# Merge and feed-forward in one stage, with the first six up projections taken on activations that lack the token's inverse root

### What is the reference?

```python
x = x + g_mix * rmsnorm(merge_branches(y_na, y_hy, gl, *out_params), norm_mix_post[layer])

h = modulate(rmsnorm(x, norm_ffn_pre[layer]), sh_ffn, sc_ffn)
x = x + g_ffn * rmsnorm(conv_ffn(h, *ffn_params), norm_ffn_post[layer])
...
def conv_ffn(h, w_up, conv_w, conv_b, w_down):
    u = dwconv(h @ w_up, conv_w, conv_b)      # three taps along the tokens
    a, val = jnp.split(u, 2, axis=-1)
    return (jax.nn.gelu(a) * val) @ w_down
```

### Which lines change?

The two phases become one block, without the clearing of semaphores and the start of a new block between them. x1 is multiplied by the norm's column (not by the inverse root) and split into raw_hi and raw_lo, with two extra columns that carry the shift. The first six of the 44 up projections run on these, three side by side while x1 is formed, then one by one. Their outputs are multiplied by the inverse root, the projected shift is added, and the product with the edge mask taken (`head`: two VectorE operations on 258 columns each). ffn_hi and ffn_lo are still formed, for chunks 6 to 43. The order of the weight splits on ScalarE changes at the start, the banks start at 2, and raw_lo lies where the gates were.

```diff
+    BANKS, FIRST_BANK = 8, 2
+    HEAD, SIDE_BY_SIDE, WHOLE_AT = 6, 3, 8
+    WIDE = LOCAL + 2
...
         @block.tensor
...
-            keep_warm(nc, core, acc[:, BANKS - 1, LOCAL:LOCAL + P], 5)
-            for n in range(KD):
-                pe.wait_ge(squared, KD + n + 1)
-                nc.tensor.matmul(ms[:, 1, 0:LOCAL], core.mean[:, :], sq_x1[:, n, :], start=(n == 0), stop=(n == KD - 1)).then_inc(ms_mm, 1)
-            keep_warm(nc, core, acc[:, BANKS - 1, LOCAL:LOCAL + P], 8)
+            keep_warm(nc, core, acc[:, OUTS - 1, WIDE:WIDE + P], 8)
+
+            pe.wait_ge(shift_lo_done, 1)
+            pe.wait_ge(ring.ready, base + SIDE_BY_SIDE)
+            for k in range(KD):
+                pe.wait_ge(raw_lo_done, k + 1)
+                for c in range(SIDE_BY_SIDE):
+                    last = raw_step(c, k)
+                    if k == KD - 1:
+                        last.then_inc(mm_done, 1)
+                if k:
+                    mean_square_x1(k - 1)
+            mean_square_x1(KD - 1)
+            for c in range(SIDE_BY_SIDE, N):
+                pe.wait_ge(ring.ready, base + c + 1)
...
+                if c >= BANKS:
+                    pe.wait_ge(conv_done, c - BANKS + 1)
+                for k in range(KD):
+                    if c == HEAD:
+                        pe.wait_ge(edged, k + 1)
+                    last = raw_step(c, k) if c < HEAD else step(c, k)
+                last.then_inc(mm_done, 1)
...
         @block.scalar
...
             for n in range(KD):
                 act.wait_ge(x1_done, n + 1)
+                nc.scalar.activation(raw_hi[:, n, 0:LOCAL], x1[:, n, :], ACT.Identity, scale=col[:, 0, n:n + 1]).then_inc(raw_hi_done, 1)
                 square(1, n, x1[:, n, :])
+                if n in (2, KD - 2):
+                    ring.split_hi(act, base + (S - 2 if n == 2 else S - 1))
             act.wait_ge(ms_whole, 1)
             nc.scalar.activation(rs[:, 1, :], rs[:, 1, :], ACT.Sqrt).then_inc(rooted, 1)
+            for c in range(SIDE_BY_SIDE):
+                shift_part(c)
             for n in range(KD):
                 act.wait_ge(normed, n + 1)
...
-            for c in range(S - 2, S):
-                ring.split_hi(act, base + c)
+                if n in (1, 3, 5, 7):
+                    ring.split_hi(act, base + S + n // 2)
+            later = {0: S + 4, 1: S + 5, 3: S + 6, 6: S + 7}
             for c in range(N):
                 act.wait_ge(mm_done, base + c + 1)
-                if 0 < c < N - 1:
+                if c in later:
+                    ring.split_hi(act, base + later[c])
+                if WHOLE_AT < c < N - 1:
                     ring.split_hi(act, base + c + S - 1)
+                if SIDE_BY_SIDE <= c < HEAD:
+                    shift_part(c)
                 if c >= 4:
                     act.wait_ge(hid_done, (c - 4) // 2 + 1)
+                if c < HEAD:
+                    act.wait_ge(headed, c + 1)
+                src = head_t[:, c % 2, 1:OWN + 1] if c < HEAD else acc[:, bank_of(c), 1:OWN + 1]
+                nc.scalar.activation(conv[:, c % 4, :], src, ACT.Identity, bias=vec_col("ff_b", c), scale=vec_col("ff_w1", c)).then_inc(centre, 1)
...
         @block.vector
...
+            def raw_low(n):
+                dve.wait_ge(raw_hi_done, n + 1)
+                stt(raw_lo[:, n, 0:LOCAL], x1[:, n, :], col[:, 0, n:n + 1], raw_hi[:, n, 0:LOCAL].bitcast(F32), ALU.mult, ALU.subtract).then_inc(raw_lo_done, 1)
+
+            spread(0)
+            spread(1)
+            for n in range(KD):
+                dve.wait_ge(scaled, n + 1)
+                tt(x1[:, n, :], x1[:, n, :], branch[:, n, :], ALU.add).then_inc(x1_done, 1)
+                spread(n + 2)
+                raw_low(n)
...
+            def head(c):
+                at = head_t[:, c % 2, :]
+                dve.wait_ge(shift_out, c + 1)
+                if c >= 2:
+                    dve.wait_ge(conv_done, c - 1)
+                tt(at, acc[:, bank_of(c), 0:LOCAL], rs[:, 1, :], ALU.mult).then_inc(head_step, 1)
+                dve.wait_ge(head_step, c + 1)
+                stt(at, at, w_shift[:, c:c + 1], edge_row[:, :], ALU.add, ALU.mult).then_inc(headed, 1)
...
+            dve.wait_ge(edges_set, 1)
+            head(0)
             for c in range(N):
+                if c + 1 < HEAD:
+                    head(c + 1)
+                o = conv[:, c % 4, :]
+                x = head_t[:, c % 2, :] if c < HEAD else acc[:, bank_of(c), :]
                 dve.wait_ge(centre, c + 1)
```

More of the change, by code:

```diff
@@ L1996, in merge_phase, with under @@
         ring = core.ring
[L1997 to L2003, removed]
+        S, mm_done, base, below = ring.slots, ring.used, KD, KD + N
+        def under(*tensors):
+            with ExitStack() as t:
+                return [t.enter_context(nc.sbuf_tensor(f"merge_{name}", shape, *dt or (F32,))) for name, shape, *dt in tensors]
+        w_raw, mix_hi, mix_lo, gated, mixed, sq, sq_x1, eps_ms = under(
+            ("w_raw", [P, RAW, KD, P]), ("mix_hi", [P, KD, LOCAL], F32R), ("mix_lo", [P, KD, LOCAL], F32R), ("gated", [P, 2, 2, LOCAL]),
+            ("mixed", [P, 2, LOCAL]), ("sq", [P, 2, LOCAL]), ("sq_x1", [P, KD, LOCAL]), ("eps_ms", [P, LOCAL]))
+        hid_hi, hid_lo = sb("hid_hi", [P, FF_CHUNKS, OWN], F32R), sb("hid_lo", [P, FF_CHUNKS, OWN], F32R)
+        conv, hid = sb("conv", [P, 4, OWN]), sb("hid", [P, 2, OWN])
+        out, sq_out = sb("out", [P, KD, OWN]), sb("sq_out", [P, KD, OWN])
+        out_rs, gain, head_t, w_shift = sb("out_rs", [P, OWN]), sb("gain", [P, KD]), sb("head_t", [P, 2, LOCAL]), sb("w_shift", [P, HEAD])
+        raw_hi, raw_lo = sb("raw_hi", [P, KD, WIDE], F32R), core.raw_lo
+        eps, table_ahead, edge_row = sb("eps", [P, 1]), sb("table_ahead", [P, 1]), sb("edge_row", [P, LOCAL])
+        branch, rs, col, x1 = core.branch, core.rs_mix, core.col, core.x1
         acc = ps("acc", [P, BANKS, BANK])
-        ms = ps("ms", [P, 2, BANK])
-        x1 = core.x1
+        ms = acc[:, OUTS:OUTS + 2, :]
         x_in = sem("x_in")
-        sq_x1, eps_ms = sb("sq_x1", [P, KD, LOCAL]), sb("eps_ms", [P, LOCAL])
         raw_in = [sem(f"raw_in{b}") for b in range(RAW)]
@@ L2012, in merge_phase @@
             sem(n) for n in ("cols", "first_mm", "gates_on", "mixed_done", "mix_hi_done", "mix_lo_done"))
-        evac, squared, ms_mm, eps_set, rooted, eps_ms_done, ms_whole, rs_done, scaled, x1_done = (
-            sem(n) for n in ("evac", "squared", "ms_mm", "eps_set", "rooted", "eps_ms_done", "ms_whole", "rs_done", "scaled", "x1_done"))
+        evac, squared, ms_mm, consts_set, rooted, eps_ms_done, ms_whole, rs_done, scaled, x1_done = (
+            sem(n) for n in ("evac", "squared", "ms_mm", "consts_set", "rooted", "eps_ms_done", "ms_whole", "rs_done", "scaled", "x1_done"))
+        shift_hi_done, shift_lo_done, raw_hi_done, raw_lo_done, edges_set = (
+            sem(n) for n in ("shift_hi_done", "shift_lo_done", "raw_hi_done", "raw_lo_done", "edges_set"))
+        shift_out, head_step, headed = sem("shift_out"), sem("head_step"), sem("headed")
+        normed, edged, act_hi_done, act_lo_done = (sem(n) for n in ("normed", "edged", "act_hi_done", "act_lo_done"))
+        centre, conv_step, conv_done, gelu_done, hid_done, hid_hi_done, hid_lo_done = (
+            sem(n) for n in ("centre", "conv_step", "conv_done", "gelu_done", "hid_done", "hid_hi_done", "hid_lo_done"))
+        out_mm, out_evac, out_squared, out_ms, out_rooted, out_rs_done, gained, out_scaled, final = (
+            sem(n) for n in ("out_mm", "out_evac", "out_squared", "out_ms", "out_rooted", "out_rs_done", "gained", "out_scaled", "final"))
+        pool_scaled, pool_final = sem("pool_scaled"), sem("pool_final")
+        mix_inverse, x1_whole = sem("mix_inverse"), sem("x1_whole")
         block_ctx = ExitStack()
@@ L2017, in merge_phase, with bank_of, finish @@
         parts = (core.y_na, core.y_hy)
+        vec_col = lambda name, c: vec[:, VEC[name] + c:VEC[name] + c + 1]
+        def bank_of(c):
+            return (FIRST_BANK + c) % BANKS
+        out_order = [bank_of(N + n) for n in range(KD)]
+        MS_BANK = out_order[0]
+        def finish(engine, ops, chunks, scaled, final):
+            engine.wait_ge(out_rs_done, 1)
+            engine.wait_ge(out_evac, KD)
+            engine.wait_ge(x1_whole, KD)
+            ops.tensor_tensor(out[:, chunks[0], :], out[:, chunks[0], :], out_rs[:, :], ALU.mult).then_inc(scaled, 1)
+            for n in chunks:
+                if n + 1 in chunks:
+                    ops.tensor_tensor(out[:, n + 1, :], out[:, n + 1, :], out_rs[:, :], ALU.mult).then_inc(scaled, 1)
+                engine.wait_ge(scaled, n - chunks[0] + 1)
+                ops.tensor_tensor(out[:, n, :], out[:, n, :], x1[:, n, 1:OWN + 1], ALU.add).then_inc(final, 1)
         @block.sync
@@ L2036, in _ @@
                 ring.load(sp, c, d["w_merge"][KD + c])
-            for c in range(S):
-                ring.load(sp, KD + c, d["w_up"][c])
```

(143 more changed lines are left out.)

158 lines of the change are left out of this document (28 added, 130 removed).

### Where does the old version spend its time?

How to read it: one execution, slowest core, us unless ns; L and a number is a source line. 1 busy time by engine, 2 the same in 40 slices (tenths; PEclk the granted TensorE clock), 3 DMA queues, 4 the chain that set the end, 5 groups by cost and what they waited for, 6 DMA issues and landing times. The chain is left out here.

```text
span 943.2 us, 13247 instructions; the slowest of 8 cores (927.9 to 943.2 us)
## 1 busy us (share of the span) xinstructions
PE 848.0 (90%) x5036; PEld 701.5 (74%) x5036; DVE 674.6 (72%) x1002; ACT 405.4 (43%) x674; POOL 402.7 (43%) x199
## 2 busy tenths in 40 slices
PE   3677999999999999998889989888988999999994
PEld 0255777777777566666689989767877999999994
DVE  4728687898985899999599678785623599966003
ACT  3536655556461423221153211355234655766332
POOL 2416402104020058787224311341334488987981
PEclk9958999999999999999999999999999999999997
DMA  7953112030102533315345987531722355555541
GB/s 209 315 177 90 44 47 78 23 101 33 58 30 71 204 117 98 96 47 152 136 174 172 273 239 224 179 121 44 273 73 106 114 183 174 180 184 187 187 156 45
DMA packets 53767, 127.67 MB, mean 135 GB/s; under 512 B 6185, under 2 KB 11953, under 8 KB 53704
## 3 DMA queue, kind: packets, MB, share of 16 engines
q1 hardware_dynamic: 44786, 105.21, 35.2%
q10 hardware_dynamic: 8918, 21.62, 7.3%
HBM read 119.00 MB, written 5.77 MB: 132 GB/s over the span
## 5 line engine op out<-in xcount | busy, mean ns | idle before, releaser
L1270 POOL TENSOR_TENSOR ring_w_lo<-ring_w_raw,ring_w_hi 128x1024 fp32r<-128x1024 f32 x74 | 180.9, 2459 | 82.6 <-ACT ring_w_hi L1265 81.5
L323 POOL TENSOR_TENSOR front_xsum<-front_xsum,front_sq 128x512 f32<-128x512 f32 (+1 forms) x35 | 47.0, 1343 | 176.9 <-ACT front_sq L510 173.0
L133 PE MATMUL front_bank<-front_act_hi,front_w_hi 128*128 128x512 f32 x256 | 111.9, 437 | 6.7 <-DVE front_act_lo L694 6.7
L1265 ACT ACTIVATE ring_w_hi<-ring_w_raw 128x1024 fp32r<-128x1024 f32 x74 | 77.9, 1055 | 61.2 <-DMA ring_w_raw<-in_w_down 31.6
L135 PE MATMUL front_bank<-front_act_hi,front_w_lo 128*128 128x512 f32 x256 | 102.4, 400 | 0.0
L133 PE MATMUL up_acc<-ffn_hi,ring_w_hi 128*128 128x258 f32 x352 | 100.3, 285 | 2.1 <-POOL ring_w_lo L1270 2.1
L134 PE MATMUL front_bank<-front_act_lo,front_w_hi 128*128 128x512 f32 x256 | 102.0, 398 | 0.0
L134 PE MATMUL up_acc<-ffn_lo,ring_w_hi 128*128 128x258 f32 x352 | 99.8, 283 | 0.0
L135 PE MATMUL up_acc<-ffn_hi,ring_w_lo 128*128 128x258 f32 x352 | 99.5, 283 | 0.0
L1027 PE MATMUL hy_own<-hy_x_own,hy_w_own 128*128 128x260 f32 x320 | 73.4, 383 | 4.6 <-DMA hy_w_own<-in_w_in 4.6
L1027 PEld LDWEIGHTS hy_own<-hy_x_own,hy_w_own 128*128 128x128 f32 x320 | 60.6, 190 | 21.3 <-issue 7.2
(11 more groups left out here) (353 smaller groups left out, 2214.8 us busy)
## 6 DMA issues: line engine op xcount, KB each, us to landing
ring_w_raw<-in_w_up SPq DMA_DIRECT2D x44, 512.0 KB, 3.6
loc_wm_and_sum<-in_w_mod SPq DMA_DIRECT2D x64, 256.0 KB, 4.3
ring_w_raw<-in_w_down SPq DMA_DIRECT2D x22, 512.0 KB, 3.4
hy_w_own<-in_w_in ACTq DMA_DIRECT2D x18, 512.0 KB, 3.5
front_wm<-in_w_mod SPq DMA_DIRECT2D x8, 1024.0 KB, 17.3
x_group<-in_x SPq DMA_DIRECT2D x24, 256.0 KB, 3.5
front_w_raw<-in_w_in SPq DMA_DIRECT2D x8, 512.0 KB, 15.8
loc_w_raw<-in_w_in ACTq DMA_DIRECT2D x8, 512.0 KB, 4.5
```

The source lines that it names most:

```text
L133: nc.tensor.matmul(out, w_hi, x_hi, start=first, stop=False)
L323: nc.gpsimd.tensor_tensor(out, out, sq[:, k % 2, 0:width(g)], ALU.add).then_inc(x_used, 1)
L1265: self.nc.scalar.activation(self.hi[:, slot, :, :], self.raw[:, slot, :, :] if there is None else there, ACT.Copy).then_inc(self.hi_done, 1)
L1270: self.nc.gpsimd.tensor_tensor(self.lo[:, slot, :, :], self.raw[:, slot, :, :] if there is None else there, self.hi[:, slot, :, :].bitcast ...
```

### What were the times without the change?

| | before |
|---|---|
| median of 3 runs | 948.73 us (944.75 to 963.25) |
| profiled execution, its own time | 945.0 us |
| its span, slowest core (cores: 927.9 to 943.2) | 943.2 us |
| busy PE, DVE, ACT, POOL over the span | 90%, 72%, 43%, 43% |
| 700 to 712 us (merge products): PE busy | 12.00 of 12.00 us |
| 720 to 732 us (seam): PE, DVE, POOL busy | 8.81, 8.38, 0.06 of 12 us |
| 760 to 795 us (up): PE, DVE, POOL busy | 33.54, 33.81, 28.40 of 35 us |
| 795 to 864 us (up): PE, DVE, POOL busy | 69.00, 56.67, 62.60 of 69 us, 575 matmuls |
| 864 to 930 us (down): PE, DVE, POOL busy | 66.00, 3.25, 47.27 of 66 us |

### Faster or slower?

Change in run time: +1.2%.

| | before | changed |
|---|---|---|
| median, same series of runs | 947.25 us | 959.44 us (958.3 to 960.85) |
| ratio, with its 95% interval | | 1.012 (1.0072 to 1.0167) |
| span of the profiled execution, slowest core | 943.2 us | 958.4 us |
| last evacuation of the merge output starts | 718.9 us | 718.4 us |
| from there to the first product with hid_hi | 145.2 us | 159.2 us |

The account below looks back on a forecast made before the run. It took TensorE's wait at the seam and its pace in the up stage, VectorE close behind, as the bounds. The 8 us gained would be given back through scaling and head: plus 7 on 948.7, so 956 us, likely 942 to 968.

Parts of the forecast that it names:

- TensorE would start the up products near 723 us: At the seam between the phases: the first three up chunks start near 723 us instead of 733.9.
- The first three chunks would end near 734 to 735: First three up chunks: VectorE gives x1 and its low part every 1.3 us; 8 us gained on TensorE.
- The scaling pass would begin near 738: VectorE forming ffn_hi and ffn_lo, 8.7 us of work: from about 738 us, where before it ran from 731.6.
- The scaling pass would be drawn out by GpSimd: ffn_hi and ffn_lo beside four GpSimd weight splits: VectorE operations take 2.29 us instead of 0.42; end near 747 to 753.
- the outer taps begin then: Outer taps on VectorE after the scaling: they begin at 747 to 753 us instead of 743.
- Chunk 6 would end about where it ended before, 754: Up chunk 6, behind the scaling: ends about where it did before, 754 us, the 8 us gain given back.
- The head would cost 5 to 12 us: First six chunks' outputs: 0.9 us more per chunk on VectorE, up to 2 more where GpSimd collides; 5 to 12 us.
- VectorE's 7 idle us up to chunk 8: Up stage to chunk 8: VectorE had some 7 us idle, which offsets part of the lateness.
- Chunk 14's tap and chunk 20 would come 4 to 15 us later: Later up stage: chunk 14's outer tap, which releases chunk 20's weight split, comes 4 to 15 us later, and so chunk 20.
- summed as 7: Whole kernel: the forecast's net sum, plus 7 us on 948.7.
- TensorE would need what it needed before from there on: From chunk 20 on: TensorE needs the same time as before, with no further gain or loss.

### Why the prediction held in direction and fell short in size

The main cause of the 12 us is this: the change makes VectorE the pacing engine of the first twenty up projections, by giving it more to do and by letting GpSimd's weight splits hold it while it does it. VectorE's added work is a raw pass (the low parts of x1 before the inverse root is known) and the head (two operations on the output of each of the first six chunks); between them lies the scaling pass, in which it forms ffn_hi and ffn_lo as before. A held operation is one of 0.16 to 0.49 us that takes 2.2 to 2.6 and ends with an operation of GpSimd. I compare by the stretch, the time from the last evacuation of the merge output to the first down projection, 145.2 us before and 159.2 us changed.

With GpSimd's part left out for up chunks 3 to 12, the stretch fell from 159.2 to 143.1 us, and the kernel to 0.997 of the time before, with raw pass and head in place. The same omission in a kernel with both phases in one block but without raw pass and head took only about 2 us, from 143.5 to between 141.2 and 142.3. So even with GpSimd's holds gone, starting early on the raw activations brought no gain over the single block alone (143.1 against 141.2 to 142.3 us). The last outer tap of chunk 0 shows the two shares: it was 21.5 us later than before, 15.2 of them went with GpSimd's part, and the remaining 6.3, which I put down to the added operations' own length, are less than the 7.5 us that VectorE's spare time takes back later. The shares of the head and of GpSimd in the stretch overlap and cannot be added: leaving out the head's operations alone took 8.4 us, and of the nine operations that GpSimd held, two lay in the raw pass, three in the scaling pass and four in the head and its taps.

Point by point:

- TensorE would start the up products near 723 us instead of 733.9: it did, at 722.9.
- The first three chunks would end near 734 to 735 against about 742.5, a gain of 8 us: they ended at 738.1, against 743.4 before, a gain of 5. VectorE gave each part of x1 every 1.4 us, not 1.3, and two low parts were held by GpSimd for 2.28 us each. The prediction had put GpSimd's hold on VectorE into the scaling pass and the head, not into this pass.
- The scaling pass would begin near 738, with the inverse root ready: it began at 741.8, for the same reason; with GpSimd's part left out it began 3.4 us sooner. This is the step that failed: GpSimd's hold on the raw pass was put at nothing, and it cost 3.4 us.
- The scaling pass would be drawn out by GpSimd and end at 747 to 753, and the outer taps begin then: three held operations made 15.1 us of 8.9, as the high end had it, but from a start 4 us later, so it ended at 756.9. The taps began at 762.3, as the head of the first two chunks, with two held operations, comes before them.
- Chunk 6 would end about where it ended before, 754: that reading was off, as before it began at 753.0 and ended at 756.1. Changed, TensorE was held at its last quarter until 756.3 and ended it at 758.0, 1.9 us late.
- The head would cost 5 to 12 us: without it the stretch was 8.4 us shorter.
- VectorE's 7 idle us up to chunk 8 would take part of it back: the lag of the taps went from 21.5 us at chunk 0 to 14.0 at chunk 14, so 7.5 came back.
- Chunk 14's tap and chunk 20 would come 4 to 15 us later, summed as 7: both came 13.5 us later in the traces' own time, 14.0 counted from the last evacuation. The sum fell short by about half, by two terms: 3.4 us at the raw pass, and the holds, which were taken at their middle where each of GpSimd's nine operations caught one of VectorE's.
- TensorE would need what it needed before from there on: it did, as the lag is still 14.0 us at the first down projection.

The Trainium skill bears on the mechanism: SBUF — State Buffer, section "Who interferes with whom", says that a VectorE instruction with two SBUF inputs contends with a GpSimd instruction that reads SBUF, and that with at most one SBUF input it does not. The trace agrees on both: the outer tap reading head_t from SBUF took up to 2,556 ns, the same line reading its chunk from PSUM 470 to 485 ns in all 38 instances, 29 of them with GpSimd at work beside it.
```profile
L2374 DVE SCALAR_TENSOR_TENSOR merge_conv<-merge_acc,vec,merge_conv x38: 470/476/485, 778.3 to 880.3; 128x256 f32<-128x256 f32 x38
L2374 DVE SCALAR_TENSOR_TENSOR merge_conv<-merge_head_t,vec,merge_conv x6: 472/481/2556, 762.3 to 776.3; 128x256 f32<-128x256 f32 x6
```

Two rivals remain to be judged. One is that the single block costs the time: alone, without raw pass and head, it had a stretch of 143.5 us, 1.7 less than before. The other is that ScalarE's new order of weight splits starves TensorE. Splitting the weights earlier, so that TensorE could run ahead, made the stretch 162.0 us: the wait turned from weights to banks, but VectorE was held twice more as well, so this alone does not clear the order. With the order as changed, however, leaving out GpSimd's part gave 143.1 us, so the order is not what costs the 14 us; a smaller share of it is not excluded. Putting the four early splits behind the scaling pass gave that pass its 8.9 us back and yet left the stretch at 158.6 us, since the holds then met the head. What stays open is how much a head whose second operation reads no SBUF tensor pair would win; that was not tried.

### What carries over to other kernels?

Before filling a gap of the busiest engine with work started early, ask which engine forms its inputs and corrects its outputs, and how far that engine is from being full over the next tens of microseconds: here TensorE's first product came 10.5 us sooner and VectorE's last tap of the first chunk 21.5 us later. Where VectorE reads two SBUF tensors in most of its operations and is never idle, count one of them for each operation of GpSimd at up to GpSimd's whole length, not at its own: here nine of GpSimd's caught nine. Where VectorE has idle time or reads PSUM, fewer are caught: in the kernel before, thirteen of GpSimd's between 740 and 776 us held six, for 1.7 to 2.6 us each. Moving those operations in time only moves the holds; fewer of them, or operands in PSUM, are what takes them away.

### What was not expected of the hardware?

- Copying the first six chunks' results to SBUF made their taps open to GpSimd's hold as well, which the same line is free of when it reads PSUM (2,556 against at most 485 ns).
- An edge product on two columns, 0.16 us by itself, took 2.19 us: the hold did not scale with the held operation, but lasted as long as GpSimd's (744.27 + 2.36 = 746.63, beside 744.46 + 2.19 = 746.65).
- With TensorE busy for 10.2 of 16 and 14.8 of 20 us, its granted clock was 0.89 and 0.91 there, where it had been 1.00 before with 15.4 and 20.0; between 780 and 810 it was 1.00 in both. The clock stood at its lower level of 1.2 GHz from 755.9 to 759.3, around the end of a wait of 2.5 us, and from 766.1 to 769.6, just behind a wait of 4.0 us, and products then followed each other every 0.22 us instead of 0.12. The kernel before has one such stretch, 732.0 to 735.4, at its first up products. How much of this reached the end of the kernel is not shown; with GpSimd's part left out the clock was 0.91 from 760 to 780 as well, and no time was lost against the kernel before.
